# Delta rule branch: its output projection in attention's last turns instead of the output phase

**Profile.** How to read it: one execution, slowest core, us unless ns; L and a number is a source line. 1 busy time by engine, 2 the same in 40 slices (tenths; PEclk the granted TensorE clock), 3 DMA queues, 4 the chain that set the end, 5 groups by cost and what they waited for, 6 DMA issues and landing times. The chain is left out here.

```text
span 897.8 us, 14215 instructions; the slowest of 8 cores (889.1 to 897.8 us)
## 1 busy us (share of the span) xinstructions
PE 786.6 (88%) x5546; PEld 697.4 (78%) x5546; DVE 517.7 (58%) x1067; ACT 354.1 (39%) x773; POOL 163.0 (18%) x163
## 2 busy tenths in 40 slices
PE   2899999999869999999999988929779868986597
PEld 1799998888748887888888888829779736766596
DVE  2554543433425777655454553896954659996681
ACT  3655541311323434333333334623233457663440
POOL 1000002632200111110000007400000115434320
PEclk9999999999979999999999999955967979999699
DMA  5643424332261344445355249101116959530341
GB/s 139 217 128 111 113 38 130 94 86 78 82 154 26 81 112 118 107 122 147 86 144 146 78 130 245 37 2 49 48 49 131 231 114 275 114 101 7 116 165 48
DMA packets 132707, 98.64 MB, mean 110 GB/s; under 512 B 14240, under 2 KB 120736, under 8 KB 132512
## 3 DMA queue, kind: packets, MB, share of 16 engines
q1 hardware_dynamic: 132640, 97.74, 41.1%
HBM read 70.98 MB, written 26.74 MB: 109 GB/s over the span
## 5 line engine op out<-in xcount | busy, mean ns | idle before, releaser
L58 PE MATMUL ap_ps<-ap_w_hi,h_hi 128*128 128x260 f32 (+1 forms) x400 | 133.9, 335 | 5.8 <-DVE ap_w_lo L416 4.3
L60 PE MATMUL ap_ps<-ap_w_hi,h_lo 128*128 128x260 f32 (+1 forms) x400 | 131.0, 328 | 0.0
L59 PE MATMUL ap_ps<-ap_w_lo,h_hi 128*128 128x260 f32 (+1 forms) x400 | 130.5, 326 | 0.0
L752 DVE SCALAR_TENSOR_TENSOR cp_acc<-cp_ps,taps,cp_acc 128x512 f32<-128x512 f32 (+2 forms) x96 | 72.0, 750 | 72.1 <-ACT cp_acc L688 69.9
L58 PE MATMUL cp_ps<-h_hi,cp_kv_hi 128*128 128x512 f32 x256 | 102.1, 399 | 5.3 <-DVE cp_kv_lo L741 5.3
L59 PE MATMUL cp_ps<-h_lo,cp_kv_hi 128*128 128x512 f32 x256 | 100.9, 394 | 0.0
L60 PE MATMUL cp_ps<-h_hi,cp_kv_lo 128*128 128x512 f32 x256 | 100.9, 394 | 0.0
L58 PEld LDWEIGHTS ap_ps<-ap_w_hi,h_hi 128*128 128x128 f32 x400 | 76.9, 192 | 12.7 <-DVE ap_w_lo L416 5.0
L60 PEld LDWEIGHTS ap_ps<-ap_w_hi,h_lo 128*128 128x128 f32 x400 | 76.8, 192 | 6.4
L59 PEld LDWEIGHTS ap_ps<-ap_w_lo,h_hi 128*128 128x128 f32 x400 | 76.9, 192 | 5.9
L58 PE MATMUL cp_ps_own<-h_hi,cp_own_hi 128*128 128x256 f32 (+1 forms) x224 | 65.5, 292 | 3.4 <-DVE cp_own_lo L741 3.4
(11 more groups left out here) (263 smaller groups left out, 1791.4 us busy)
## 6 DMA issues: line engine op xcount, KB each, us to landing
w_stage<-in_w_in SPq DMA_DIRECT2D x48, 512.0 KB, 5.6
ap_x_ring<-in_x SPq DMA_DIRECT2D x16, 512.0 KB, 5.1
k_s<-ap_x_ring SPq DMA_DIRECT2D x32, 256.0 KB, 2.8
a_s<-cp_out_t SPq DMA_DIRECT2D x32, 256.0 KB, 3.6
early_keys<-k_s SPq DMA_DIRECT2D x12, 512.0 KB, 20.2
v_s<-ap_v_out SPq DMA_DIRECT2D x16, 256.0 KB, 2.8
dl_K<-a_s SPq DMA_DIRECT2D x16, 256.0 KB, 5.9
dl_V<-a_s SPq DMA_DIRECT2D x16, 256.0 KB, 4.6
```

The lines of the kernel that those rows point to most:

```text
L58: nc.tensor.matmul(out, w_hi, x_hi, start=first, stop=False)
L59: nc.tensor.matmul(out, w_hi, x_lo, start=False, stop=False)
L60: return nc.tensor.matmul(out, w_lo, x_hi, start=False, stop=last)
L752: nc.vector.scalar_tensor_tensor(part, bank(turn, back, start), taps[:, tap_tile(turn), TAPS - 1 - back:TAPS - back], part, ALU.mult, ALU. ...
```

**Starting point.**

| | us |
|---|---|
| time, median of 3 runs | 898.65 (896.8 to 900.25) |
| time of the profiled execution | 899.48 |
| its span, slowest core | 897.8 (cores: 889.1 to 897.8) |
| mean granted clock of TensorE, slowest core | 0.933 |

**Task.**

```python
def chunk_gated_delta_rule(q, k, v, g, beta):    # S_t = a_t (I - b_t k_t k_t^T) S_{t-1} + b_t k_t v_t^T,  o_t = S_t^T q_t
...
def reference(x, norm_w, w_in, ...):
    h = rms_norm(x, norm_w)
    proj = h @ w_in                               # split into both branches' q, k, v, z and the merge gates
    ...
    o_a = chunk_gated_delta_rule(q_a, k_a, v_a, g, beta)
    o_a = rms_norm(o_a.transpose(0, 2, 1, 3), dn_norm_w).astype(x.dtype)
    o_a = o_a.reshape(B, T, DN_WIDTH) * jax.nn.silu(z_a)
    y_a = o_a @ w_out_a
    ...
    o_b = diff_attention(q_b, k_b, v_b, lam)      # (softmax(q1 k1^T/sqrt d) - lam * softmax(q2 k2^T/sqrt d)) v
    o_b = (rms_norm(o_b, da_norm_w) * (1.0 - LAMBDA_INIT)).astype(x.dtype)
    o_b = o_b.reshape(B, T, DA_WIDTH) * jax.nn.silu(z_b)
    y_b = o_b @ w_out_b

    y = jax.nn.sigmoid(gate_a) * y_a + jax.nn.sigmoid(gate_b) * y_b
    x = x + y @ w_out
    return x
```

**Change tried.**

`w_out_a` is split during attention: ScalarE writes the high parts over the keys of head 1, GpSimd subtracts and writes the low parts over the keys of head 2, when their last scores are done. Both buffers, and the four PSUM banks of the scores, are now allocated so that they outlive attention. In turns 32 to 39, which have no scores, PE projects one tile of 128 channels of branch A each, behind the transposes of the turn, into the score banks. `o_delta` is branch A's gated output. The output phase splits only the four rows of `w_out_b` before it starts (GpSimd one of them), projects branch B alone, and VectorE multiplies the two branches by their gates in two instructions instead of one. The last projection goes into the score banks as well. The next four weight rows (the first of `w_out`) are loaded at the end of attention.

```diff
+        keys1 = all_phases.enter_context(nc.sbuf_tensor("early_keys1", [P, 2, SEQ], F32R, side="right"))
+        self.keys = [sb("keys0", [P, 2, SEQ]), keys1]
...
 
-    RAW, GATES = 8, 4
+    RAW, GATES, BRANCH = 8, 4, WIDTH // P
     ROWS = [(name, j) for name, n in (("w_out_a", WIDTH // P), ("w_out_b", WIDTH // P), ("w_out", D_MODEL // P)) for j in range(n)]
 
-    def __init__(self, nc, ctx):
+    def __init__(self, nc, ctx, keys1):
         sb = lambda n, s, d=F32: ctx.enter_context(nc.sbuf_tensor("ahead_" + n, s, d))
         sem = lambda n: ctx.enter_context(nc.semaphore("ahead_" + n))
         self.rows = sb("rows", [P, self.RAW, D_MODEL])
         self.o = sb("o", [P, HEADS, 2, OWN], F32R)
         self.gates = sb("gates", [P, self.GATES, 2, OWN])
+        self.keys2 = sb("keys2", [P, 2, SEQ], F32R)
+        self.wa_hi, self.wa_lo = (tile[:, :, :].rearrange("p a (b d) -> p (a b) d", d=D_MODEL) for tile in (keys1, self.keys2))
+        self.psum = ctx.enter_context(nc.psum_tensor("ahead_psum", [P, 4, NB], F32))
+        self.branch_a = lambda n: self.psum[:, n // 2, n % 2 * OWN:(n % 2 + 1) * OWN]
...
+    BRANCH = k.ahead.BRANCH
+    after_scores = [i for i, turn in enumerate(turns) if turn["main"] is None][0]
+    for j in range(BRANCH):
+        at = [i for i, turn in enumerate(turns) if turn["step"] == STEPS - BRANCH + j and turn["main"] is not None]
+        turns[at[2]]["row_hi"] = j
+        late = [i for i, turn in enumerate(turns) if turn["step"] == STEPS - 2 + j // 2 and turn["main"] is not None]
+        turns[late[1 + 2 * (j % 2)]]["row_lo"] = j
+    for n in range(KT):
+        turns[after_scores + n]["branch"] = n
...
         danw = sb("danw", [P, 1])
-        psS = ctx.enter_context(nc.psum_tensor("at_psS", [P, S_RING, 2, NB], F32))
+        psS = k.ahead.psum[:, :, :].rearrange("p (s c) n -> p s c n", c=2)
         psA = ctx.enter_context(nc.psum_tensor("at_psA", [P, A_RING, 4, P], F32))
...
                     load_z(h + 1)
+            for j in range(BRANCH):
+                sp.wait_ge(s_wlo, j + 1)
+                k.ahead.load_row(sp, ins, k.ahead.RAW + j)
...
 
+            def row_lo(j):
+                if j == 0:
+                    pool.wait_ge(s_S, 2 * cu(3 * GB, 0))
+                pool.wait_ge(s_whi, j + 1)
+                nc.gpsimd.tensor_tensor(k.ahead.wa_lo[:, j, :], k.ahead.rows[:, j, :], k.ahead.wa_hi[:, j, :].bitcast(F32),
+                                        ALU.subtract).then_inc(s_wlo, 1)
...
                 if turn["tail"] is not None and turn["tail"] < CU:
                     scale(turn["tail"])
+                if "row_lo" in turn:
+                    row_lo(turn["row_lo"])
...
+            def row_hi(j):
+                if j == 0:
+                    act.wait_ge(s_S, 2 * cu(2 * GB, 0))
+                act.wait_ge(k.ahead.s_rows[j], 16)
+                nc.scalar.activation(k.ahead.wa_hi[:, j, :], k.ahead.rows[:, j, :], ACT.Copy).then_inc(s_whi, 1)
...
                     squares(turn["group"]["squares"])
+                if "row_hi" in turn:
+                    row_hi(turn["row_hi"])
...
 
+            def branch(n):
+                if n == 0:
+                    pe.wait_ge(s_ex, 2 * (S_RING + CU))
+                    pe.wait_ge(s_wlo, BRANCH)
+                o = k.early_loads.o_delta
+                cols = slice(n * P, (n + 1) * P)
+                for c in range(BRANCH):
+                    split3(nc, k.ahead.branch_a(n), k.ahead.wa_hi[:, c, cols], k.ahead.wa_lo[:, c, cols],
+                           o[:, c, 0, :], o[:, c, 1, :], c == 0, c == BRANCH - 1)
...
                     out_transpose(turn["group"]["transpose"])
+                if "branch" in turn:
+                    branch(turn["branch"])
...
     PIECES = len(ROWS)
-    on_pool = lambda j: j < RAW and j % 3 == 2
+    on_pool = lambda j: j == KA + 1
     with ExitStack() as ctx:
         sem = lambda n: ctx.enter_context(nc.semaphore("out_" + n))
         sb = lambda n, s, d=F32: ctx.enter_context(nc.sbuf_tensor("out_" + n, s, d))
-        w_hi, w_lo = sb("w_hi", [P, PIECES, D_MODEL], F32R), sb("w_lo", [P, PIECES, D_MODEL], F32R)
+        hi, lo = sb("w_hi", [P, PIECES - KA, D_MODEL], F32R), sb("w_lo", [P, PIECES - KA, D_MODEL], F32R)
+        w_hi, w_lo = (lambda j, cols=slice(0, D_MODEL): hi[:, j - KA, cols]), (lambda j, cols=slice(0, D_MODEL): lo[:, j - KA, cols])
         y, y_hi, y_lo = sb("y", [P, 2, TC]), sb("y_hi", [P, NT, TC], F32R), sb("y_lo", [P, NT, TC], F32R)
         raw = lambda j: k.ahead.rows[:, j % RAW, :]
         xt = raw
-        o, gates = (k.early_loads.o_delta, k.ahead.o), k.ahead.gates
-        psY = ctx.enter_context(nc.psum_tensor("out_psY", [P, RING, 2, TC], F32))
-        psX = ctx.enter_context(nc.psum_tensor("out_psX", [P, UNITS, NB], F32))
+        o, gates = k.ahead.o, k.ahead.gates
+        psY = ctx.enter_context(nc.psum_tensor("out_psY", [P, RING, NB], F32))
+        psX = k.ahead.psum
         s_x = sem("x_loaded")
         s_whi, s_lo_v, s_lo_p = sem("w_hi_ready"), sem("w_lo_ready_vector"), sem("w_lo_ready_pool")
...
 
-            engine.wait_ge(s_lo_p if on_pool(j) else s_lo_v, sum(on_pool(i) == on_pool(j) for i in range(j + 1)))
+            engine.wait_ge(s_lo_p if on_pool(j) else s_lo_v, sum(on_pool(i) == on_pool(j) for i in range(KA, j + 1)))
 
         def split_lo(engine, op, j, done):
-            engine.wait_ge(s_whi, j + 1)
-            op.tensor_tensor(w_lo[:, j, :], raw(j), w_hi[:, j, :].bitcast(F32), ALU.subtract).then_inc(done, 1)
+            engine.wait_ge(s_whi, j - KA + 1)
+            op.tensor_tensor(w_lo(j), raw(j), w_hi(j).bitcast(F32), ALU.subtract).then_inc(done, 1)
 
         @block.sync
...
             def gated(n):
+                dve.wait_ge(k.ahead.s_gates[n % RING], (n // RING + 1) * 16)
+                nc.vector.tensor_tensor(gates[:, n % RING, 0], k.ahead.branch_a(n), gates[:, n % RING, 0], ALU.mult)
                 dve.wait_ge(s_y, n + 1)
-                dve.wait_ge(k.ahead.s_gates[n % RING], (n // RING + 1) * 16)
-                nc.vector.tensor_tensor(gates[:, n % RING], psY[:, n % RING], gates[:, n % RING], ALU.mult).then_inc(s_t, 1)
+                nc.vector.tensor_tensor(gates[:, n % RING, 1], psY[:, n % RING, 0:TC], gates[:, n % RING, 1], ALU.mult).then_inc(s_t, 1)
 
             def y_low(n):
...
         def _(pe):
-            def branch(n, b):
+            def branch(n):
                 if n >= RING:
                     pe.wait_ge(s_t, n - RING + 1)
                 cols = slice(n * P, (n + 1) * P)
                 for c in range(KA):
-                    j = b * KA + c
+                    j = KA + c
                     if n == 0:
                         wait_split(pe, j)
-                    last = split3(nc, psY[:, n % RING, b, :], w_hi[:, j, cols], w_lo[:, j, cols],
-                                  o[b][:, c, 0, :], o[b][:, c, 1, :], c == 0, c == KA - 1)
-                if b:
-                    last.then_inc(s_y, 1)
+                    last = split3(nc, psY[:, n % RING, 0:TC], w_hi(j, cols), w_lo(j, cols),
+                                  o[:, c, 0, :], o[:, c, 1, :], c == 0, c == KA - 1)
+                last.then_inc(s_y, 1)
 
             def project(u):
                 tok, cols = slice(u // HALVES * P, (u // HALVES + 1) * P), slice(u % HALVES * NB, (u % HALVES + 1) * NB)
+                pe.wait_ge(s_t, 2 * (u + 1))
                 for c in range(NT):
                     if u == 0:
                         pe.wait_ge(s_ylo, c + 1)
                         wait_split(pe, 2 * KA + c)
                     last = split3(nc, psX[:, u, :], y_hi[:, c, tok], y_lo[:, c, tok],
-                                  w_hi[:, 2 * KA + c, cols], w_lo[:, 2 * KA + c, cols], c == 0, c == NT - 1)
+                                  w_hi(2 * KA + c, cols), w_lo(2 * KA + c, cols), c == 0, c == NT - 1)
                 last.then_inc(s_mm, 1)
 
-
-            for b in range(2):
-                for n in range(RING):
-                    branch(n, b)
-            for n in range(RING, NT):
-                for b in range(2):
-                    branch(n, b)
+            for n in range(NT):
+                branch(n)
             for u in range(UNITS):
                 project(u)
```

More of the change, by code:

```diff
@@ L1370, in tiles @@
         self.o_delta = all_phases.enter_context(nc.sbuf_tensor("early_o_delta", [P, HEADS, 2, OWN], F32R, side="right"))
-        self.keys = [sb("keys0", [P, 2, SEQ]), sb("keys1", [P, 2, SEQ])]
+        keys1 = all_phases.enter_context(nc.sbuf_tensor("early_keys1", [P, 2, SEQ], F32R, side="right"))
+        self.keys = [sb("keys0", [P, 2, SEQ]), keys1]
         self.values = sb("values", [P, TT, HEAD], F32)
@@ L1495, in phase_attention @@
         early = k.early_loads
-        keys2 = sb("keys2", [P, 2, SEQ], F32R)
+        keys2 = k.ahead.keys2
         kk = [early.keys[0], early.keys[1], keys2, early.keys[0]]
@@ L1525, in phase_attention @@
         s_ohi, s_olo = sem("out_hi"), sem("out_lo")
```

(15 more changed lines are left out.)

**Outcome.** About level: a run takes 0.36% more time than it did.

The kernel after took 901.87 us (median of 15 runs; before 898.65). The ratio after to before is 1.0036, with a 95% interval of 1.0022 to 1.0050: slower by 0.36%, or 3.2 us (2.0 to 4.5). In some executions of either kernel the cores of one die show a lower clock and take longer (four of these 15 after, three of 15 before); every ratio here is taken without them, the two medians are of all runs.

A forecast was written before the change was run, and what follows sets the result against it. No single engine bounds it: PE waits on VectorE's combine in attention's last turns, and both share the output phase's bound. 8.5 us lost, 4 gained: 4 slower on 898.65, shaded to 3.5; likeliest 902 us, range 894.5 to 908.

The forecast's parts named there:

- Matmuls: 11.5 us put in, 4.4 us in PE's waits, 7 us on the path: Attention's last turns: 96 moved matmuls take 11.5 us; PE's gaps take 4.4, the other 7 us delay the end of attention.
- the two waits that were counted: Attention's last turns: PE idles 1.63 and 2.80 us before transposes that wait for a combine; these gaps take 4.4 us.
- GpSimd's subtractions: 1.5 us reach the chain, the rest falls into its idle time: Attention: four subtractions of about 3.1 us each; half of one, 1.5 us, reaches the chain, the others fall into GpSimd's idle time.
- First gating 7.2 us earlier: Output phase: four splits and half the branch matmuls ahead of it go, so it moves from 854.7 to about 847.5 us.
- Longer rounds, 1.2 us: Output phase: each 2.6 us round grows by about 0.15 us, as one VectorE product becomes two; 1.2 us back.
- The last projections meet a half clock, about 2 us: End of output phase: PE, half empty, may fall to the 0.50 clock; the last projections then lose about 2 us.
- its way to the other side: Whole kernel: attention loses only 3 us, clock holds, output phase saves 7: 894 us; chance of over half a per cent faster 0.18.

**Why the prediction was right.**

The prediction said 902 us, slower by 3.4, from attention losing more than the output phase wins; 901.87 was measured (+0.36%, interval 0.22 to 0.50%). The main cause of the outcome: the moved work isn't free where it was put. Measured between fixed GpSimd operations, as the mean of eight cores, attention lost 9.3 us. In its last stretch, from the third head's rstd (the reciprocal root of the mean square, one operation per head) to the last low part of the output, 96 matmuls filled PE beyond its old waits: 19.7 us, and 14.8 us with the matmuls left out, so 4.9 us. The two stretches ahead, from the first head's rstd to the second's and on to the third's, lost 4.1 us to GpSimd's subtractions and their waits: 28.7 and 22.8 us, and 25.3 and 22.1 us without both. The output phase won 4.2 us. With either part alone left out the kernel is level with the one before (ratios 1.0009 and 1.0011, both intervals around 1). With the matmuls out and the subtractions and ScalarE's copies cut to 2 columns it gains 1.1%, but that holds a gain of some 4 us from GpSimd's changed order (below); both parts left out together with GpSimd's waits was not run. Ordered by steps: moving the splits alone into attention cost 6.6 us by the stretches, moving the matmuls after them won 1.3 us back.

Step by step:

- *Matmuls: 11.5 us put in, 4.4 us in PE's waits, 7 us on the path.* Right in kind, too large. PE went from 14.57 to 24.43 of the 25 us from 815 to 840 busy, and the path grew by 4.9 us. More waiting was filled than the two waits that were counted: PE's idle time in this window was 10.4 us before and is 0.6 now.
- *GpSimd's subtractions: 1.5 us reach the chain, the rest falls into its idle time.* This is the step that was mis-sized. They do stand in GpSimd's idle time, but what counts is what VectorE does meanwhile. Net they cost 4.1 us. Gross it is 8.4 us: with the same order of operations, but 2 columns for 1024, the two stretches took 24.4 and 18.7 us instead of 28.7 and 22.8. VectorE's combine of the two softmaxes took 2.81 us beside a subtraction instead of 1.51, others 2.22 and 1.44 instead of 0.74, and the clamp ahead of the mean square 2.46 instead of 1.12. The other 4.3 us are what GpSimd's changed order is worth, which was not foreseen at all. By the waits for ScalarE alone, with no subtraction, GpSimd's later scalings start when VectorE is past its normalising (0.43 instead of 1.23 us), PE waits 1.31 instead of 2.68 us for the next combine, and its clock stays at 1.00: the second stretch took 19.4 instead of 22.1 us, and the kernel 894.94 instead of 897.86 us. The operations of 2 columns bring the rest, as the clamp (0.28 instead of 1.12 us) and a combine (0.75 instead of 1.51) no longer stand beside a scaling.
- *First gating 7.2 us earlier.* 7.3 us, from the last operation of attention to the first merge. With the matmuls put back into the output phase, the splits still ahead, it was 0: this gain is the matmuls', not the splits'.
- *Longer rounds, 1.2 us.* 1.4 us from first to last merge, but not by the mechanism that was named, so this agreement is luck. VectorE's second product lengthened a round by 0.06 us (2.61 to 2.67), not 0.15: 0.4 us in all. The other 1.1 us stand between the first two merges (1.44 to 2.56 us, on one core 2.16), where VectorE waits 1.80 instead of 0.75 us for PE, whose clock there is 0.50 and was 1.00 (core 3).
- *The last projections meet a half clock, about 2 us.* 1.7 us from the last merge to the end. PE's clock was 1.00 from 870 to 880 us before and 0.66 after, and PE stood idle between the groups of the rounds ahead. The Trainium skill, "TensorE: Matmul & The Clock Gate", section "What's actually happening", says that a hardware monitor sets the clock by how busy PE has been; the trace agrees. That the clock makes the whole 1.7 us is read from the rows, no run changed it alone.

The sum was luck in part. The two misses in attention nearly cancel (2 us too much for PE, 2.6 too little for GpSimd). The terms also add up to 4.5 us (8.5 - 4), which the prediction gave as 4 and then shaded to 3.5; its way to the other side adds up to 894.65 us (898.65 + 3 - 7), given as 894. Nor is the measured 3.2 us what the mechanism costs: by the stretches it is 5.3 us, and the average over the eight cores' spans moved by 5.2 (891.5 to 896.7). The time is that of the slowest core, which stood 4.2 us above this average before and 2.9 after. In the profiled executions the cores scatter mostly ahead of the first rstd (767.7 to 777.4 us before, 768.2 to 774.2 after); what makes them scatter wasn't tested.

The clock takes part in attention as well. From the first to the second rstd seven cores took 28.9 us and one 27.3. PE, timeline, core 3 after (the first row waits for the combine that a subtraction stretched to 1.44 us) and windows of the same core:

```profile
781.58 0.75 PE L1827 MATMUL at_psA<-ident,at_E 128*128 128x128 f32 x4 [1.99 <-DVE at_E L1737]
```

```profile
780.00:782.00 2.00, 0.42 (x4) 0.43 (x5) 2.00 (x4) 1.06 (x5) 0.97 (x1) 1.00 0.00 0
782.00:784.00 2.00, 2.00 (x9) 1.36 (x6) 2.00 (x6) 1.64 (x4) 0.00 (x0) 0.50 0.00 0
```

Before the change the wait at this place was 1.30 us and the clock stayed at 1.00. At 1.99 us it fell to 0.50 on core 3, and on the core that took 27.3 us, with a wait of 2.00 us, it did not. Where it falls, the scores behind it run at half speed and the stretch grows by 1.6 us more. But this loss is not new, it has changed places: before, the clock fell in the second stretch (0.92 on the mean) on seven cores, which took 21.7 to 22.3 us, and not on the eighth, which took 20.7, all with a wait of 2.68 us. After, seven cores kept 1.00 in that stretch, with waits of 2.20 and 2.51 us. So the length of one wait alone doesn't decide whether the clock falls, and what does was not tested. Cores with the clock at 1.00 throughout a stretch lost 2.0 us in the first (25.3 to 27.3) and 2.1 in the second (20.7 to 22.8): that is what GpSimd's part cost apart from the clock.

**What to carry to other kernels.**

GpSimd's idle time is not free room: price an operation put there by the SBUF operations of VectorE that it will stand beside, and put it where VectorE works from PSUM or waits. Work moved into an engine's waits pays only up to those waits, and what is won behind must be charged with what it empties: the matmuls won 7.3 us at the head of the output phase, but cost 4.7 us in attention and 1.5 us in longer rounds and lost clock, which left 1.1 to 1.3 us, far less than the 4.1 us that GpSimd's share cost. When parts of a change are tested, cut an operation to a few columns and also take it out with its waits: the two differ by what the order alone is worth, here 4 us. A term that comes out at its size isn't confirmed by that: look where the time stands, as with the rounds here.

**What the runs showed of the hardware.**

In these rows a VectorE operation on SBUF that starts beside a GpSimd operation stands until GpSimd is done, and the wait shows as a longer duration, not as idle time: an operation on 128x2 elements took 0.99 us instead of 0.15, a combine 2.81 instead of 0.74. The Trainium skill, "SBUF — State Buffer", section "SBUF: two separate sides", calls the port pair that the two engines share "an **exclusive lock**, not a bandwidth split" for the whole instruction. The rows agree, with that combine's end 0.55 us behind the end of the subtraction. The same page of the Trainium skill, section "Who interferes with whom", counts `tensor_scalar`, which can use both ports for its one input, among the operations that can meet the lock, and `tensor_reduce` not. Here the clamp, a `tensor_scalar`, went from 0.28 us (subtraction cut to 2 columns) to 2.46 us, while the maxima, `tensor_reduce` operations, stayed at 1.28 us a pair; as they read PSUM, they don't show what a `tensor_reduce` on SBUF would do.

Semaphore waits put on GpSimd, without any work, made a kernel faster: 894.94 us instead of 897.86 without them (ratios to the kernel before 0.9969, interval 0.9953 to 0.9985, and 1.0011, interval 0.9984 to 1.0038), with one stretch at 19.4 us on all eight cores instead of 21.9 to 22.4. A later start of work that isn't urgent can be worth microseconds: on core 3 half of it was time that PE no longer waited, half its clock, which stayed at 1.00 instead of 0.92.
